# Probabilities times values in rounded parts, two query tiles at a time, in the second attention

**Profiler page.** The page is one execution under the profiler, slowest core; times in us unless marked ns, Lnnn a source line. Parts: engine busy times, 40 slices in busy tenths (PEclk is TensorE's granted clock), DMA queues, the critical chain, the costliest instruction groups (busy, mean ns, idle before and its releaser), DMA issues.

```text
span 1735.4 us, 24655 instructions
## 1 busy us (share of the span) xinstructions
PE 1692.2 (98%) x8729; PEld 1380.6 (80%) x8729; DVE 1015.5 (59%) x1600; ACT 842.2 (49%) x1472; POOL 703.9 (41%) x795
## 2 busy tenths in 40 slices
PE   8999999989999999999999999999999999999998
PEld 6877777767786667878888888887888888888887
DVE  5578785687558864376658757777534533222222
ACT  5465665787366654356542354565423431313131
POOL 2634444426542015311123432333345465555554
PEclk9999999999999999999999999999999999999999
DMA  7362624222231003201058511112233223333333
GB/s 224 110 190 78 191 89 116 91 86 83 79 89 44 21 13 88 61 25 37 25 165 262 180 52 47 50 37 61 61 91 92 84 86 97 98 97 97 97 97 109
DMA packets 217150, 160.55 MB, mean 93 GB/s; under 512 B 8333, under 2 KB 190614, under 8 KB 217046
## 3 DMA queue, kind: packets, MB, share of 16 engines
q1 hardware_dynamic: 201758, 125.50, 25.2%
q10 hardware_dynamic: 15288, 33.66, 5.7%
HBM read 156.98 MB, written 2.16 MB: 92 GB/s over the span
## 4 chain that ended last, share of the span: by engine, by line
PE 66%; issue 11%; DVE 8%; POOL 7%; ACT 7%; DMA 1%; ACTq 0%; POOLq 0%; SPq 0%; DVEq 0%
PE ps L666 14%; PE ps L670 14%; PE ps L667 14%; POOL wl L616 7%; PE ps L3192 3%; PE ps L3195 3%; PE ps L3193 3%; PE ps L2242 2%; DVE mod_late L2638 2%; PE ps L2224 2%; PE ps L1688 1%; PE ps L2231 1%; PE ps L2788 1%; ACT wh L629 1%; PE ps L1656 1%
## 5 line engine op out<-in xcount | busy, mean ns | idle before, releaser
L616 POOL TENSOR_TENSOR wl<-raw,wh 128x256 fp32r<-128x256 f32 (+1 forms) x775 | 680.5, 909 | 972.3 <-ACT wh L629 972.2
L666 PE MATMUL ps<-ah,wh 128*128 128x512 f32 (+1 forms) x1144 | 456.9, 399 | 5.3 <-DVE al L794 2.2
L670 PE MATMUL ps<-ah,wl 128*128 128x512 f32 (+1 forms) x1144 | 446.7, 391 | 0.2
L667 PE MATMUL ps<-al,wh 128*128 128x512 f32 (+1 forms) x1144 | 445.7, 390 | 0.0
L629 ACT ACTIVATE wh<-raw 128x1024 fp32r<-128x1024 f32 (+1 forms) x220 | 230.7, 1049 | 300.1 <-PE ps L670 143.2
L666 PEld LDWEIGHTS ps<-ah,wh 128*128 128x128 f32 (+1 forms) x1144 | 213.6, 187 | 58.5 <-issue 6.8
L670 PEld LDWEIGHTS ps<-ah,wl 128*128 128x128 f32 (+1 forms) x1144 | 213.4, 187 | 49.6 <-POOL wl L616 2.4
L667 PEld LDWEIGHTS ps<-al,wh 128*128 128x128 f32 (+1 forms) x1144 | 213.8, 187 | 43.8 <-issue 1.7
L666 PE MATMUL ps<-bh,wh 128*128 128x512 f32 (+1 forms) x332 | 133.8, 403 | 1.7 <-DVE bl L1494 1.6
L670 PE MATMUL ps<-bh,wl 128*128 128x512 f32 (+1 forms) x332 | 130.5, 393 | 0.8 <-POOL wl L616 0.7
L667 PE MATMUL ps<-bl,wh 128*128 128x512 f32 (+1 forms) x332 | 129.9, 391 | 0.0
(11 more groups left out here) (470 smaller groups left out, 2956.8 us busy)
## 6 DMA issues: line engine op xcount, KB each, us to landing
raw<-w_mlp SPq DMA_DIRECT2D x64, 512.0 KB, 3.9
raw<-w_in SPq DMA_DIRECT2D x52, 512.0 KB, 3.8
raw<-ssm_w_in SPq DMA_DIRECT2D x40, 512.0 KB, 4.0
ada_late<-w_ada ACTq DMA_DIRECT2D x16, 1024.0 KB, 7.1
ada_raw<-w_ada ACTq DMA_DIRECT2D x16, 512.0 KB, 4.5
cum_rows<-cum_saved ACTq DMA_DIRECT2D x16, 512.0 KB, 3.9
raw<-ssm_w_out SPq DMA_DIRECT2D x16, 512.0 KB, 3.4
raw<-mla_w_in SPq DMA_DIRECT2D x11, 512.0 KB, 3.9
```

Of the source, the lines that this page charges most:

```text
L616: nc.gpsimd.tensor_tensor(wl[:, s, part], raw[:, s, part], wh[:, s, part].bitcast(F32), ALU.subtract).then_inc(lo_ready, LOW_PIECES * (par ...
L666: nc.tensor.matmul(dst, w_hi[k], x_hi[k], start=k == 0, stop=False)
L667: nc.tensor.matmul(dst, w_hi[k], x_lo[k], start=False, stop=False)
L670: ins = nc.tensor.matmul(dst, w_lo[k], x_hi[k], start=False, stop=k == n - 1)
```

**Old kernel.**

| | us |
|---|---|
| median of 3 runs | 1738.36 |
| lowest and highest run | 1737.71, 1742.78 |
| span of the profiled execution | 1735.4 |
| second attention, first `scores` to last `low` | 742.8 to 890.3 |

**Computes.**

```python
qx = apply_rope_2(rms_norm_2(split_heads(aq, N_Q_HEADS, HEAD_DIM), q_norm), cos, sin)
kx = apply_rope_2(rms_norm_2(split_heads(ak, N_KV_HEADS, HEAD_DIM), k_norm), cos, sin)
vx = split_heads(av, N_KV_HEADS, HEAD_DIM)
...
attn_x = gqa_attention(qx, jnp.concatenate([kx, kc], axis=1), jnp.concatenate([vx, vc], axis=1))
# and in gqa_attention, for each block of queries:
    s = jnp.einsum('bqhgd,bkhd->bhgqk', q_blk, k, preferred_element_type=jnp.float32) * (HEAD_DIM ** -0.5)
    p = jax.nn.softmax(s, axis=-1).astype(v.dtype)
    return jnp.einsum('bhgqk,bkhd->bqhgd', p, v)
```

**Patch.** The values and the turned probabilities are split into rounded parts. `v_hi` and `v_lo` take the place of `v_tok`: three copies on ScalarE and three subtractions on VectorE in the entry, where three copies on VectorE stood. `pt_hi` and `pt_lo` take the place of `g_probs_t`; each holds two tiles side by side (256 columns) and there is one of each. `copy_turned(n)` writes `pt_hi`, and a new VectorE step `turned_low(n)`, once for each of the 32 tiles, subtracts it from banks 6 and 7 into `pt_lo`. `outputs` is called for a pair of tiles, 18 matmuls of 256 columns, after the transposes of the tile behind the pair. `turn_probs(n+1)` now waits for `turned_low(n)`, and `copy_turned(n)` of an even tile for the `outputs` of the pair before. To make room, `p_sq` and `p_rstd` shrink and `p_sin` and `pt_hi` move to other addresses; some semaphores are shared.

```diff
-        v_tok = r("v_tok", [P, KT, KVH * HD])
-        p_sq = r("p_sq", [P, TA])
-        p_rstd = r("p_rstd", [P, TA])
+        v_hi, v_lo = (r(f"v_{n}", [P, KT, KVH * HD], F32R) for n in ("hi", "lo"))
+        p_sq = r("p_sq", [P, T])
+        p_rstd = r("p_rstd", [P, T])
...
-        g_probs_t = r("g_probs_t", [P, 2, KT, P])
+        pt_hi, pt_lo = at("pt_hi", [P, KT, 2 * P], F32R, norm_v_at), r("pt_lo", [P, KT, 2 * P], F32R)
...
             def turn_probs(n):
                 pe.wait_ge(sem("g_probs_ready"), n + 1)
-                pe.wait_ge(*((sem("g_copied"), n) if n else (sem("k_ln"), KVH)))
+                pe.wait_ge(*((sem("vp_low"), V_PARTS + n) if n else (sem("k_ln"), KVH)))
...
-            def outputs(n):
-
-                j, t = divmod(n, TT)
-                pe.wait_ge(sem("g_copied"), n + 1)
-                if t == 0:
+            def outputs(pair):
+
+                j, half = divmod(pair, 2)
+                pe.wait_ge(sem("g_copied"), 2 * pair + 2)
+                if half == 0:
                     pe.wait_ge(acc_free[1], ACC0["gqa"][1] + 1 + j + 1)
-                v = slice(j // QPK * HD, (j // QPK + 1) * HD)
+                v, dst = slice(j // QPK * HD, (j // QPK + 1) * HD), bank(1)[:, half * 2 * P:(half + 1) * 2 * P]
                 for k in range(KT):
-                    ins_ = nc.tensor.matmul(bank(1)[:, t * P:(t + 1) * P], v_tok[:, k, v], g_probs_t[:, n % 2, k], start=k == 0, stop=k == KT - 1)
-                ins_.then_inc(sem("g_o"), 1)
+                    nc.tensor.matmul(dst, v_hi[:, k, v], pt_hi[:, k], start=k == 0, stop=False)
+                    nc.tensor.matmul(dst, v_lo[:, k, v], pt_hi[:, k], start=False, stop=False)
+                pe.wait_ge(sem("vp_low"), V_PARTS + 2 * pair + 2)
+                for k in range(KT):
+                    ins_ = nc.tensor.matmul(dst, v_hi[:, k, v], pt_lo[:, k], start=False, stop=k == KT - 1)
+                ins_.then_inc(sem("g_o"), 2)
...
                 turn_probs(n)
-                if n:
-                    outputs(n - 1)
-            outputs(NQ - 1)
+                if n and n % 2 == 0:
+                    outputs(n // 2 - 1)
+            outputs(NQ // 2 - 1)
...
             def copy_turned(n):
                 act.wait_ge(sem("g_turned"), n + 1)
-                if n >= 2:
-                    act.wait_ge(sem("g_o"), n - 1)
-                nc.scalar.activation(g_probs_t[:, n % 2].rearrange("p k n -> p (k n)"), ps[:, 6:8].rearrange("p b n -> p (b n)")[:, 0:TA],
-                                     ACT.Copy).then_inc(sem("g_copied"), 1)
+                if n and n % 2 == 0:
+                    act.wait_ge(sem("g_o"), n)
+                nc.scalar.activation(pt_hi[:, :, n % 2 * P:(n % 2 + 1) * P], turned_at(), ACT.Copy).then_inc(sem("g_copied"), 1)
...
+            for part in range(V_PARTS):
+                act.wait_ge(*((sem("gv_projected"), part + 1) if part < 2 else (unit_done, unit("gqa", 0, 1) + 1 + CREDIT)))
+                nc.scalar.activation(v_hi[:, 2 * part:2 * part + 2], bank((6, 7, 3)[part]).rearrange("p (t d) -> p t d", t=2),
+                                     ACT.Copy).then_inc(sem("vo_high"), 1)
...
+            def turned_low(n):
+                dve.wait_ge(sem("g_copied"), n + 1)
+                cols = slice(n % 2 * P, (n % 2 + 1) * P)
+                nc.vector.tensor_tensor(pt_lo[:, :, cols], turned_at(), pt_hi[:, :, cols].bitcast(F32), ALU.subtract).then_inc(sem("vp_low"), 1)
...
                 if t == 0 and j + 1 < QH:
                     turned_q(j + 1)
+                turned_low(n)
                 if n == TT + 1:
                     low_k(1)
```

More of the change, by code:

```diff
@@ L2071, in _build @@
         k_feat = r("k_feat", [P, KVH, TA])
-        v_tok = r("v_tok", [P, KT, KVH * HD])
-        p_sq = r("p_sq", [P, TA])
-        p_rstd = r("p_rstd", [P, TA])
+        v_hi, v_lo = (r(f"v_{n}", [P, KT, KVH * HD], F32R) for n in ("hi", "lo"))
+        p_sq = r("p_sq", [P, T])
+        p_rstd = r("p_rstd", [P, T])
         p_cos = r("p_cos", [P, T])
-        p_sin = r("p_sin", [P, T])
+        p_sin = at("p_sin", [P, T], F32, ARENA_END + 2 * KVH * TA * 4)
         q_hi, q_lo = r("q_hi", [P, 2, T], F32R), at("q_lo", [P, 2, T], F32R, gos_at)
@@ L2134, in _build @@
         NQ = QH * TT
+        V_PARTS = KT // 2
+        turned_at = lambda: ps[:, 6:8].rearrange("p b n -> p (b n)")[:, 0:TA].rearrange("p (k n) -> p k n", n=P)
         PROJECT = {1: range(0, 2), 2: range(2, 5), 3: range(5, DC)}
@@ L2161, in sum_k @@
                 pe.wait_ge(sem("k_squared"), 2 * n + 2)
-                pe.wait_ge(*((sem("k_ln"), n) if n else (sem("gv_taken"), 2)))
+                pe.wait_ge(*((sem("k_ln"), n) if n else (sem("vp_low"), 2)))
                 nc.tensor.matmul(bank(6), ones[:], k_sq[n][:, 0:T], start=True, stop=True)
@@ L2212, in scores @@
                 if n == 0:
-                    pe.wait_ge(sem("gv_taken"), 3)
+                    pe.wait_ge(sem("vp_low"), 3)
                 if n == 0:
@@ L2336, in copy_turned @@
                 act.wait_ge(sem("g_turned"), n + 1)
-                if n >= 2:
-                    act.wait_ge(sem("g_o"), n - 1)
-                nc.scalar.activation(g_probs_t[:, n % 2].rearrange("p k n -> p (k n)"), ps[:, 6:8].rearrange("p b n -> p (b n)")[:, 0:TA],
-                                     ACT.Copy).then_inc(sem("g_copied"), 1)
+                if n and n % 2 == 0:
+                    act.wait_ge(sem("g_o"), n)
+                nc.scalar.activation(pt_hi[:, :, n % 2 * P:(n % 2 + 1) * P], turned_at(), ACT.Copy).then_inc(sem("g_copied"), 1)
             def high(j):
                 act.wait_ge(sem("g_o"), TT * (j + 1))
-                nc.scalar.activation(bh[:, j], bank(1), ACT.Copy).then_inc(sem("g_high"), 1)
+                nc.scalar.activation(bh[:, j], bank(1), ACT.Copy).then_inc(sem("vo_high"), 1)
             def stack_high(j):
@@ L2457, in take_v @@
             def take_v(part):
-                dve.wait_ge(*((sem("gv_projected"), part + 1) if part < 2 else (unit_done, unit("gqa", 0, 1) + 1 + CREDIT)))
-                nc.vector.tensor_copy(v_tok[:, 2 * part:2 * part + 2], bank((6, 7, 3)[part]).rearrange("p (t d) -> p t d", t=2)
-                                      ).then_inc(sem("gv_taken"), 1)
+                dve.wait_ge(sem("vo_high"), part + 1)
+                tiles = slice(2 * part, 2 * part + 2)
+                nc.vector.tensor_tensor(v_lo[:, tiles], bank((6, 7, 3)[part]).rearrange("p (t d) -> p t d", t=2), v_hi[:, tiles].bitcast(F32),
+                                        ALU.subtract).then_inc(sem("vp_low"), 1)
             def top(n):
@@ L2473, in scale @@
                                         ALU.mult).then_inc(sem("g_probs_ready"), 1)
+            def turned_low(n):
+                dve.wait_ge(sem("g_copied"), n + 1)
+                cols = slice(n % 2 * P, (n % 2 + 1) * P)
+                nc.vector.tensor_tensor(pt_lo[:, :, cols], turned_at(), pt_hi[:, :, cols].bitcast(F32), ALU.subtract).then_inc(sem("vp_low"), 1)
             def low(j):
-                dve.wait_ge(sem("g_high"), j + 1)
+                dve.wait_ge(sem("vo_high"), V_PARTS + j + 1)
                 nc.vector.tensor_tensor(bl[:, j], bank(1), bh[:, j].bitcast(F32), ALU.subtract).then_inc(acc_free[1], 1)
@@ L2490, in dve_gqa @@
             lr_low(1, 0, slice(0, T), bank(0, slice(0, 32)))
-            for part in range(3):
+            for part in range(V_PARTS):
                 take_v(part)
```

**Forecast.** TensorE bounds the second attention before the change, VectorE's lane after: 14.6 us (six heads) + 6.0 (last two) give span 1756.0; median 2.96 over it, 1759.0; clock falls +3.3 give 1762 us, range 1748 to 1772.

**Outcome.** Run time went up by 1.3%.

The changed kernel takes 1761.95 us (median of 4 runs, 1759.79 to 1763.41) against 1738.03 us for the kernel before in the same job: ratio 1.0132, 95% interval [1.0116, 1.0149]. The execution profiled has a span of 1760.5 us, 25.1 more than before. TensorE's granted clock is 0.996 of full speed over the whole span, so slow stretches are a small part of it.

A forecast was written before the change was run, and what follows sets the result against it.

The forecast's parts named there:

- The bound: Second attention: VectorE's lane, 21.1 us a head against TensorE's 17.8, sets the pace; TensorE's busy share falls to about 85%.
- The added step: turned_low on VectorE, four a head: taken as 0.87 us each, 3.48 a head, ends 0.54 and 0.95.
- The outputs: TensorE's 18 matmuls for a pair take 2.16 us, 0.36 less than before; its work a head falls from 18.5 to 17.8.
- The value split: Entry, three ScalarE copies and three VectorE subtractions: hidden while TensorE projects q and k, nothing taken; 1.8 us if uncovered.
- The clock: TensorE's gaps ahead of sum_q: half of six bring the clock to 1.2 GHz, about 1.1 us each, +3.3 us.
- the wait for the copy at t = 3: VectorE, free at 819.13, waits 0.8 us a head for the copy, which stands behind ScalarE's take_q and ends at 819.91.
- 0.6 at t = 2: VectorE waits 0.6 us a head for the copy, which stands behind the outputs because pt_hi is a single buffer.
- Six heads without falls: Second attention, first to last sum_q: 21.1 us a head against 18.66, six heads 14.6 us more.
- the last two heads: Last sum_q to end of last low: 37.9 us against 31.9, 6.0 more; even-tile copy waits 0.6, 1.2 and 1.2.
- The sum: Whole kernel: 14.6 + 6.0 = 20.6 us, span 1756.0; median 2.96 over it, 1759.0; clock +3.3, rounded to 1762 us.
- The upper end of the range: 1772 us: turned_low at its upper end (2.6), value copies uncovered (1.8), and all six clock falls.
- TensorE would stay the bound: Rival: turned_low fits into VectorE's spare time, the stage shrinks by 5.8 us, 1732.6 us; chance 0.07.

The follow-up runs named there:

- experiment 1: Changed kernel without the 32 turned_low subtractions; the third set of matmuls takes pt_hi instead, transposes wait for the copy: 1740.07 us, 1.0009.
- experiment 11: From experiment 10: products with the low part of the probabilities a tile later, behind the odd tile's scores: 1736.70 us, 0.9980.
- experiment 4: Changed kernel with 16 unread matmuls of 256 columns filling TensorE's gap ahead of sum_q: 1759.00 us, 1.0116.
- experiment 3: Changed kernel with copy_turned ahead of take_q in ScalarE's queue at t = 3: 1764.92 us, 1.0148.
- experiment 6: Experiment 3 with the split of the next weights also moved a tile later: 1762.01 us, 1.0133.
- experiment 2: Kernel before, with 31 added VectorE subtractions of 768 elements into a spare tile, for which nobody waits: 1751.44 us, 1.0074.
- experiment 5: Changed kernel with turned_low in VectorE's wait for the exponential, outputs ahead of the even tile's transposes, projection parts dealt to match: 1757.57 us, 1.0106.
- experiment 7: From experiment 5: sum_q of the next head behind the pair's output products, not ahead: 1769.09 us, 1.0175.
- experiment 8: From experiment 5: sum_q between the high and low products, the head's low behind turned_low: 1750.56 us, 1.0068.
- experiment 9: From experiment 8: the two residual steps (gained) and stack_low a tile earlier on VectorE: 1741.72 us, 1.0014.
- experiment 10: From experiment 9: transposes of an even tile between the high and low products of the pair before: 1738.94 us, 1.0000.

**Why the prediction came out.**

**What was right.** *The bound.* VectorE's lane became the limit, and TensorE's waits moved to `sum_q`, 2.4 to 2.5 us each (forecast 2.5 to 3), with 87% busy in a head (85). *The added step*: 0.94 to 0.95 us, handing on after 0.87 to 0.88, the value taken. *The outputs*: 2.24 for 2.16 us a pair; experiments 1 and 11 put TensorE's work in a head at 17.74 and 17.61 (17.8). *The value split*: nothing on the path; from the last matmul of the value projection to the first `sum_q` pass 34.86 us, 34.87 before. *The clock*: three of six gaps fell, 22.05 and 21.93 in place of 20.87 us are 1.2 and 1.1 us each (1.1), and experiment 4 prices all three at about 3 (3.3). Half of six was a choice between one row that fell and one that did not, and in experiment 3 four fell: that it was three is luck. The path of a fall is as forecast: behind the three falls VectorE waits 1.09, 0.98 and 1.03 us at t = 0 for the copy behind the slowed outputs.

**The step that failed: the wait for the copy at t = 3.** The prediction read 0.62 us for the scaling from one head and found VectorE free 0.8 us before the copy. In the changed kernel five of the six heads have no such wait. In them the scaling of that tile takes 1.12 to 1.16 us, because GpSimd's weight split runs beside it, and ends 0.2 us behind the copy. VectorE's timeline of the kernel before held the sign of it, in a head that was not read:

```profile
872.55 1.06 DVE L2472 TENSOR_SCALAR g_probs<-g_probs,g_rinv 128x768 f32<-128x768 f32 x1
```

So 0.54 us of stretched step stood where 0.8 of wait was counted; with 0.75 instead of 0.6 at t = 2, the head is 16.23 + 3.48 + 0.54 + 0.75 = 21.0 by rows, measured 20.87, forecast 21.1. Six heads without falls gained 13.3 us (14.6). The two causes hide each other. In the sixth head of the changed kernel the scaling is stretched less, and there VectorE does wait for the copy; on its timeline:

```profile
870.42 0.78 DVE L2482 TENSOR_SCALAR g_probs<-g_probs,g_rinv 128x768 f32<-128x768 f32 x1
871.41 0.96 DVE L2488 TENSOR_TENSOR pt_lo<-ps,pt_hi 128x768 fp32r<-128x768 f32 x1 [0.20 <-ACT pt_hi L2345]
```

`turned_low` starts 0.99 us behind the scaling here, 1.04 to 1.08 in the five others. So the copy alone would have cost not 0.8 but about 0.45 us (0.99 - 0.54, an estimate from these rows): in the row that the prediction read the copy started 0.51 us behind the scaling, here 0.14. Experiment 3 took the copy away and gained nothing, because the stretched scaling ended last; experiment 6 took both away, and the stretch came back in the residual steps. No run moves the split alone.

**The term that was too small: the last two heads.** 6.0 forecast, 8.4 measured, of which about 1.1 is the third fall. VectorE waits 0.75, 1.34 and 1.34 us for copies at the even tiles (0.6, 1.2, 1.2), which is 0.4 of the missing 1.3; the rest I did not place.

**The sum.** A span of 1759.3 was forecast (1756.0 and 3.3 for the clock), 1760.5 measured; the median lay 1.45 us over that span, not 2.96. Neither number is what lies around the recorded instructions: each run takes 1.8 us more than its own span (1762.32 against 1760.5), and the rest is that the median is another execution than the profiled one. Heads too long by 1.3, a last leg too short by 1.3, 1.4 us behind the stage that nobody had forecast (there one fall of the clock lies at 1005): that the medians agree within 0.1 us is partly errors that cancel, and luck. The upper end of the range, 1772, is 2 us over the sum of the terms named for it (1759.0 + 2.6 + 1.8 + 6.6 = 1770.0).

**The rivals.** That TensorE would stay the bound (1732.6) rested on spare time in VectorE's lane; experiment 2 refutes it as the code stood. Experiments 5 to 11 show where its condition could be had: the prediction named 1.06 us of waiting behind each maximum as a wait that "no faster TensorE removes", counted it as lane, and did not say that another step may stand in it. With `turned_low` there, and with what must be early ahead of what may be late, the same work gives 1736.7 us, 4 us above that rival.

**What to carry to other kernels.**

A wait of a fixed length in an engine's queue is the place for an added step; behind it, the step costs its full length once what the engine had to spare is used up, even if it was 69% busy (in a head of experiment 2 four steps of 0.87 us, with 2.3 us to spare, made 1.8 us more, the long scaling included). The move alone is not enough: experiment 5 brought 4.4 of the 25 us, the orders of experiments 8 to 11 the rest. Read a step's duration in every round of the loop, not in one, and look what other engines run beside the longest. When a change bunches work, look which short waits lay hidden beside it where it stood before, and put the result that starts the longest chain ahead of any instruction that waits.

**What the runs showed of the hardware.**

GpSimd's split stretches some VectorE steps and not others: the one-operand scaling from 0.62 to between 1.12 and 1.16 us, two residual steps from 1.40 to 1.88 together, but not a step that reads an accumulator bank (0.68 against 0.67); and GpSimd's own four steps went from 2.83 to 3.77 us. Other rows tell a wait from a slower rate: where GpSimd splits in one step of 1024 columns, the scaling ends 0.41 us behind that step's end, whether it began 0.37 us before this end (the changed kernel, first row, with the scaling at 870.42 above) or 1.03 us before it (experiment 5, the other two). From GpSimd's and VectorE's timelines:

```profile
868.40 2.39 POOL L616 TENSOR_TENSOR wl<-raw,wh 128x1024 fp32r<-128x1024 f32 x1 [18.15 <-ACT wh L629]
...
864.90 2.39 POOL L616 TENSOR_TENSOR wl<-raw,wh 128x1024 fp32r<-128x1024 f32 x1 [17.37 <-ACT wh L629]
866.26 1.44 DVE L2482 TENSOR_SCALAR g_probs<-g_probs,g_rinv 128x768 f32<-128x768 f32 x1
```

So the scaling waits for the GpSimd step that is running, and takes 0.78 or 1.44 us by how much of that step is left. The Trainium skill, page "SBUF — State Buffer", section "SBUF: two separate sides", says that the two engines share a pair of ports as a lock: a VectorE step in a two-port mode, or with two inputs in SBUF, and a GpSimd step that reads SBUF exclude each other, and the one that starts first keeps the ports for its whole instruction. Which steps were stretched agrees with it, and so do the two ends 0.41 us behind GpSimd's.

The granted clock is not decided by the length of a gap alone: of gaps of 2.39 to 2.51 us in one execution three were followed by a stretch at 1.2 GHz and three were not. The gap of 1.23 us ahead of the first `sum_q` was followed by one in experiments 1, 9 and 11, and by none in the other traces.
